# Rotated queries from rope rows alone: six query banks instead of eight, and a new order of VectorE's work around them

**Profile.** How to read it: one execution, slowest core, us unless ns; L and a number is a source line. 1 busy time by engine, 2 the same in 40 slices (tenths; PEclk the granted TensorE clock), 3 DMA queues, 4 the chain that set the end, 5 groups by cost and what they waited for, 6 DMA issues and landing times.

```text
span 1470.6 us, 26585 instructions; the slowest of 8 cores (1463.6 to 1470.6 us)
## 1 busy us (share of the span) xinstructions
PE 1348.0 (92%) x8224; PEld 693.7 (47%) x8224; DVE 851.6 (58%) x1526; ACT 692.5 (47%) x1361; POOL 98.2 (7%) x302
## 2 busy tenths in 40 slices
PE   3989999999989999999999999999999899999995
PEld 1544545546444454544644444454554445455462
DVE  0658384472585758265285856638339483844716
ACT  1343635538433462734834354373663436364380
POOL 1010100000001010100101010010000101000000
PEclk9999999999999999999999999999999999999998
DMA  9953123130131413023023222422113232120301
GB/s 170 228 113 112 27 69 69 30 122 2 30 122 30 122 30 122 2 50 101 13 63 84 66 80 34 118 31 78 45 30 122 31 116 28 68 64 1 115 2 58
DMA packets 27926, 102.74 MB, mean 70 GB/s; under 512 B 3472, under 2 KB 3600, under 8 KB 27024
## 3 DMA queue, kind: packets, MB, share of 16 engines
q1 hardware_dynamic: 22176, 78.17, 17.2%
q0 software_dynamic: 5616, 22.87, 10.3%
HBM read 90.35 MB, written 33.55 MB: 84 GB/s over the span
## 4 chain that ended last, share of the span: by engine, by line
PE 72%; DVE 17%; issue 6%; ACT 3%; DMA 1%; DVEq 1%; POOL 0%; ACTq 0%; POOLq 0%
PE pb L301 23%; PE pb L465 14%; PE pb L389 9%; PE pb L430 8%; PE pb L428 8%; PE pb L331 8%; DVE xres L635 4%; DVE xres L639 2%; DMA mats_bf<-cst_mats 1%; ACT pT L538 1%; PE pb L325 1%; DVE xres L732 1%; DVE stats L735 1%; DVE yT L710 1%; DVE yT L721 1%
## 5 line engine op out<-in xcount | busy, mean ns | idle before, releaser
L301 PE MATMUL pb<-xT,w_in_bf 128*128 128x512 bf16 x2432 | 562.2, 382 | 52.7 <-DVE Kn L647 26.4
L301 PEld LDWEIGHTS pb<-xT,w_in_bf 128*128 128x128 bf16 x2432 | 234.8, 98 | 332.0 <-issue 69.2
L538 ACT ACTIVATE pT<-pb 128x512 bf16<-128x512 f32 (+3 forms) x640 | 319.5, 534 | 48.6 <-PE pb L430 28.1
L465 PE MATMUL pb<-w_out_bf,yT 128*128 128x512 bf16 x1024 | 227.5, 381 | 28.7 <-DVE yT L721 28.7
L389 PE MATMUL pb<-Vaug,pT 128*128 128x129 bf16 x2176 | 230.2, 222 | 24.9 <-ACT pT L538 13.1
L389 PEld LDWEIGHTS pb<-Vaug,pT 128*128 128x128 bf16 x2176 | 169.7, 98 | 147.0 <-issue 39.2
L698 DVE RECIPROCAL rs<-pb 128x2 f32<-128x2 f32 x128 | 21.8, 170 | 360.6 <-PE pb L389 358.4
L428 PE MATMUL pb<-qn,Kn 128*128 128x512 bf16 (+3 forms) x640 | 224.1, 350 | 0.0
L430 PE MATMUL pb<-qr,kdup 128*128 128x512 bf16 (+3 forms) x640 | 223.5, 351 | 0.0
L465 PEld LDWEIGHTS pb<-w_out_bf,yT 128*128 128x128 bf16 x1024 | 98.2, 98 | 150.5 <-issue 37.8
L278 POOL TENSOR_SCALAR_AFFINE_SELECT pT<-pT 128x128 bf16<-128x128 bf16 x256 | 76.2, 309 | 1291.7 <-ACT pT L538 1288.5
(11 more groups left out here) (76 smaller groups left out, 1052.3 us busy)
## 6 DMA issues: line engine op xcount, KB each, us to landing
xres<-x SPq DMA_DIRECT2D x64, 512.0 KB, 8.6
out<-xres SPq DMA_DIRECT2D x64, 512.0 KB, 2.7
xT<-x_tr POOLq DMA_DIRECT2D x32, 512.0 KB, 9.2
scrX<-positions SPq DMA_DIRECT2D x16, 256.0 KB, 9.4
w_in_bf<-w_in POOLq DMA_DIRECT2D x2, 1024.0 KB, 43.2
w_out_bf<-w_out POOLq DMA_DIRECT2D x1, 2048.0 KB, 73.6
Vaug<-w_ut SPq DMA_DIRECT2D x1, 2048.0 KB, 17.5
Kn<-w_uq SPq DMA_DIRECT2D x1, 2048.0 KB, 36.2
```

What stands on the lines that cost most here:

```text
L301: m = pe.matmul(banks[bank][:], lhsT=w_in_bf[:, ORDER[i], kc, :], rhs=xT[:, n % 2, kc, :], start=(kc == 0), stop=(kc == 7))
L465: m = pe.matmul(banks[RING[k]][:], lhsT=yT[:, c, tt * 128:(tt + 1) * 128], rhs=w_out_bf[:, c, half * 512:(half + 1) * 512], start=(c == 0) ...
L538: act.activation(out=pT[:, step % 4, c0:TG], in_=banks[s % 4][:, c0:TG], func=AF.Exp, scale=SCALE).then_inc(a_exp, 1)
```

**Old kernel.**

| what | us |
|---|---|
| median of 3 runs | 1474.76 |
| lowest of 3 runs | 1473.44 |
| the profiled execution, own time | 1471.73 |
| its span on the slowest core | 1470.6 |
| TensorE busy | 1348.0 |
| VectorE busy | 851.6 |
| ScalarE busy | 692.5 |

**Task.**

```
h = x @ w_in                  # x_q 512, x_kv 256, k_rope 64, gate_a 512, u_pool 512, gate_b 512
q = (rms_norm(x_q) @ w_uq)    # 4 heads of 128 "nope" + 64 "rope" features
kv = (rms_norm(x_kv) @ w_ukv) # 4 heads of 128 keys + 128 values
q_rope, k_rope = apply_rope(...)       # [t1*cos - t2*sin, t1*sin + t2*cos]
s = q_nope . k_nope + q_rope . k_rope  # then causal softmax, times v
y_a = attention * silu(gate_a)
y_b = pooling mixer(u_pool) * silu(gate_b)   # trailing windows 2/4/8/16
x = layer_norm(alpha * x + concat(y_a, y_b) @ w_out)
```

**Change tried.** Four things are changed together.

- **Queries in six banks.** `w_uq` is laid out as nope of head 0, rope columns of heads 0 and 1, rope of heads 2 and 3, nope of heads 1, 2, 3: 768 columns instead of 1024. MIDDLE has 14 second products, 27 entries instead of 29, and its last four are chunk 17, chunk 18, second 12, second 13. `rope_queries` makes `qr` from a bank of two heads: for each head 64 rows are multiplied by the cosine half and again by the sine half of `tabT`, four instructions for two heads. The sign that the halves' swap needs is in the key: `kdup` rows 64 to 127 hold the key's second half and the negated first half. `roped_key` has six instructions instead of four.
- **VectorE's middle order**: keys 0 and 1 ahead of `finish` 3, keys 2 and 3 behind it, then L675; `rope_queries` of heads 0 and 1 behind `query` 0, those of heads 2 and 3 behind `window` 2; where tg is 0, windows 1 and 0 both come ahead of `query` 2.
- **Around the output**: the multiplication by gate b is moved into the normalising of attention (behind head 2, or head 3 where tg is 0), and `table` is moved behind the four multiplications by gate a.
- **Others**: a small exponential on ScalarE (semaphore `a_dum`) ahead of attention; TensorE's wait for the constant matrices is moved behind the six early chunks of group 0; waits are renumbered.

```diff
-NB = 12
+NS = 14
+NB = 16
+Q_LEFT = {8: 5, 9: 9, 10: 13, 11: 14, 12: 15, 13: 16}
...
-             (SECOND, 12), (SECOND, 13), (CHUNK, 17), (CHUNK, 18), (SECOND, 14), (SECOND, 15)])
+             (CHUNK, 17), (CHUNK, 18), (SECOND, 12), (SECOND, 13)])
...
-            pe.wait_ge(d_mats, 16)
             for i in range(EARLY):
                 early_chunk(0, i)
+            pe.wait_ge(d_mats, 16)
...
                         if s == 0:
-                            pe.wait_ge(v_second, NB * n + 9)
-                            pe.wait_ge(a_chunk, NA * n + act_no(16) + 1)
+                            pe.wait_ge(v_second, NB * n + Q_LEFT[11])
+                            pe.wait_ge(a_chunk, NA * n + act_no(17) + 1)
                         elif s == 3:
-                            pe.wait_ge(a_chunk, NA * n + NA)
+                            pe.wait_ge(v_second, NB * n + Q_LEFT[13])
...
+                act.activation(out=smalls[:, 4:5], in_=smalls[:, 2:3], func=AF.Exp).then_inc(a_dum, 1)
...
-                ve.tensor_tensor(out=kdup[0:64, t0:t0 + TG], in0=scrX[0:64, :], in1=tabu[0:64, :],
+                ve.tensor_tensor(out=kdup[0:32, t0:t0 + TG], in0=scrX[0:32, :], in1=tabu[0:32, :],
+                                 op=ALU.subtract).then_inc(v_kr, 1)
+                ve.tensor_tensor(out=kdup[32:64, t0:t0 + TG], in0=scrX[32:64, :], in1=tabu[32:64, :],
                                  op=ALU.add).then_inc(v_kr, 1)
-                ve.wait_ge(v_kr, 4 * n + 3)
-                ve.tensor_copy(out=kdup[64:128, t0:t0 + TG], in_=kdup[0:64, t0:t0 + TG]).then_inc(v_kr, 1)
+                ve.wait_ge(v_kr, 6 * n + 4)
+                ve.tensor_copy(out=kdup[64:96, t0:t0 + TG], in_=kdup[32:64, t0:t0 + TG]).then_inc(v_kr, 1)
+                ve.tensor_scalar(out=kdup[96:128, t0:t0 + TG], in0=kdup[0:32, t0:t0 + TG], scalar1=-1.0, scalar2=None,
+                                 op0=ALU.mult).then_inc(v_kr, 1)
...
+            def rope_queries(n, pair):
+                bank = banks[bank_of(SECOND, 9 + pair)]
+                ve.wait_ge(p_second, NS * n + 9 + pair + 1)
+                for a in range(2):
+                    rows = bank[64 * a:64 * a + 64, :]
+                    ve.tensor_tensor(out=qr[0:64, 2 * pair + a, :], in0=rows, in1=tabT[0:64, :], op=ALU.mult).then_inc(v_second, 1)
+                    ve.tensor_tensor(out=qr[64:128, 2 * pair + a, :], in0=rows, in1=tabT[64:128, :],
+                                     op=ALU.mult).then_inc(v_second, 1)
...
                 ve.wait_ge(a_rms, 6 * n + 6)
+                key(n, 0)
+                key(n, 1)
+                if n > 0:
+                    finish(n - 1, 3)
+                key(n, 2)
+                key(n, 3)
                 ve.tensor_tensor(out=tabT[:], in0=tabT[:], in1=rinvq[:], op=ALU.mult).then_inc(v_tq, 1)
-                for h in range(4):
-                    key(n, h)
                 ve.wait_ge(v_tq, n + 1)
                 n_win, n_halo = window(n, 3, 0, n_win, n_halo)
                 query(n, 0)
+                rope_queries(n, 0)
                 n_win, n_halo = window(n, 2, 1, n_win, n_halo)
+                rope_queries(n, 1)
                 query(n, 1)
                 if tg == 0:
                     n_win, n_halo = window(n, 1, 2, n_win, n_halo)
+                    n_win, n_halo = window(n, 0, 3, n_win, n_halo)
                 query(n, 2)
-                if tg == 0:
-                    n_win, n_halo = window(n, 0, 3, n_win, n_halo)
                 query(n, 3)
```

More of the change, by code:

```diff
@@ L84, in build_nc @@
     g_cols = din("g_cols", [128, 6])
-    w_uq = din("w_uq", [128, 4, 1024])
+    w_uq = din("w_uq", [128, 4, 768])
     w_ukv = din("w_ukv", [128, 2, 1024])
@@ L187, in build_nc @@
         a_val = sem("a_val")
+        a_dum = sem("a_dum")
         v_pw = sem("v_pw")
@@ L330, in second @@
                     for kc in range(4):
-                        m = pe.matmul(banks[bank][:], lhsT=w_uq_bf[:, kc, (b - 8) // 2, (b % 2) * 128:(b % 2) * 128 + 128],
+                        m = pe.matmul(banks[bank][:], lhsT=w_uq_bf[:, kc, b - 8, :],
                                       rhs=xq_bf[:, kc, :], start=(kc == 0), stop=(kc == 3))
@@ L339, in bank_left @@
                     if kind == CHUNK and i == KR_AT:
[L340 removed]
+                        pe.wait_ge(v_kr, 6 * n + 1)
                     elif kind == CHUNK:
@@ L347, in bank_left @@
                     else:
-                        pe.wait_ge(v_second, NB * n + i - 3)
+                        pe.wait_ge(v_second, NB * n + Q_LEFT[i])
                 elif n > 0:
@@ L580, in prepare_second @@
                 for kc in range(4):
-                    ve.tensor_scalar(out=w_uq_bf[:, kc].rearrange("p h c -> p (h c)"), in0=stg_uq[:, kc, :], scalar1=gcol[:, kc:kc + 1],
+                    ve.tensor_scalar(out=w_uq_bf[:, kc].rearrange("p a c -> p (a c)"), in0=stg_uq[:, kc, :], scalar1=gcol[:, kc:kc + 1],
                                      scalar2=None, op0=ALU.mult).then_inc(v_wuq, 1)
@@ L650, in query @@
             def query(n, h):
-                ve.wait_ge(p_second, 16 * n + 8 + 2 * h + 1)
-                ve.tensor_tensor(out=qn[:, h, :], in0=banks[bank_of(SECOND, 8 + 2 * h)][:], in1=rinvq[:],
+                i = 11 + h - 1 if h else 8
+                ve.wait_ge(p_second, NS * n + i + 1)
+                ve.tensor_tensor(out=qn[:, h, :], in0=banks[bank_of(SECOND, i)][:], in1=rinvq[:],
                                  op=ALU.mult).then_inc(v_second, 1)
-                ve.wait_ge(p_second, 16 * n + 8 + 2 * h + 2)
-                ve.tensor_tensor(out=qr[:, h, :], in0=banks[bank_of(SECOND, 9 + 2 * h)][:], in1=tabT[:],
-                                 op=ALU.mult).then_inc(v_second, 1)
+            def rope_queries(n, pair):
[6 more added lines that the diff above has]
+                                     op=ALU.mult).then_inc(v_second, 1)
             n_win = n_halo = 0
@@ L670, in vector_program @@
                     finish(n - 1, 2)
-                    finish(n - 1, 3)
                 else:
@@ L705, in vector_program @@
                         n_win, n_halo = window(n, 1 - h, 2 + h, n_win, n_halo)
[L707 to L710, removed]
+                    if h == (2 if tg > 0 else 3):
+                        ve.wait_ge(v_pooled, 4 * n + 4)
+                        for g in range(4):
+                            ve.wait_ge(a_chunk, NA * n + act_no(15 + g) + 1)
+                            ve.tensor_tensor(out=yT[:, 4 + g, :], in0=yT[:, 4 + g, :], in1=sgb[:, g, :],
+                                             op=ALU.mult).then_inc(v_yTb, 1)
+                for tt in range(4):
+                    pv = banks[O_BANK[tt]][:].bitcast(BF16)[:, 0:512].rearrange("p (a b) -> p a b", a=4)
+                    ve.wait_ge(p_oT, 4 * n + tt + 1)
+                    ve.tensor_tensor(out=yT[:, 0:4, tt * 128:(tt + 1) * 128], in0=pv, in1=sga[:, :, tt * 128:(tt + 1) * 128],
+                                     op=ALU.mult).then_inc(v_yTa, 1)
                 if tg == NTG - 1:
@@ L716, in vector_program @@
                     table(n + 1)
[L718 to L722, removed]
                 if n == 0:
@@ L758, in _consts @@
         cols[p, 1] = 0.25 if p < 64 else 0.0
-        cols[p, 2] = 6.2831845 if 64 <= p < 96 else -6.2831845
+        cols[p, 2] = -6.2831845
     pc = np.ones((128, 4, HALO), np.float32)
@@ L779, in _laid_out @@
     w_ut = w["w_in"][:, 1344:1856].reshape(1024, 4, 128).transpose(2, 1, 0)
-    head = np.concatenate([np.arange(0, 192), np.arange(160, 192), np.arange(128, 160)])
-    w_uq = w["w_uq"].reshape(4, 128, 4, 192)[:, :, :, head].reshape(4, 128, 1024).transpose(1, 0, 2)
+    heads = np.arange(768).reshape(4, 192)
+    q_columns = np.concatenate([heads[0, :128], heads[:, 128:].reshape(-1), heads[1, :128], heads[2, :128], heads[3, :128]])
+    w_uq = w["w_uq"][:, q_columns].reshape(4, 128, 768).transpose(1, 0, 2)
     w_ukv = w["w_ukv"].reshape(2, 128, 4, 2, 128).transpose(1, 0, 3, 2, 4).reshape(128, 2, 1024)
```

14 lines of the change are left out of this document (7 added, 7 removed).

**Estimate beforehand.** TensorE, busy for 1348.0 of 1470.6 us, was taken as the bound, level with VectorE from output to scores. Terms 40.3 - 4.0 - 1.0 + 5.0 + 1.1 = 41.4 off 1471.73 gave 1430.3, stated as 1432; range 1411 to 1452.

**After the run.** Change in run time: -3.2%.

The changed kernel takes 0.9675 of the time of the one before (95% interval 0.9653 to 0.9697). The profiled execution took 1425.69 us against 1471.73: 46.0 less, where 41.4 was forecast. Executions with a die at a lower clock are left out of the ratios: two of this kernel's, which took 1475.61 and 1486.71, and the profiled one of e9, which is therefore read on its cores 2 to 7.

The account below looks back on a forecast made before the run.

Parts of the forecast that it names:

- Output order: Gate b and table moved: TensorE's wait for L721 goes, 1.95 us a group; VectorE, without slack, gains only 0.83 at `finish` 0.
- Rival B: VectorE slower: rope steps 0.79 apart, residual's evacuation another 0.5 later; 1.2 us a group, 1452 us; chance 0.12.
- Keys: TensorE's middle chunks: wait of 0.70 us left for key 0, new one of 1.26 for key 2; reordering alone gains nothing.
- Rope key and rope queries: VectorE steps changing partitions start 0.71 us apart, not 0.60: `roped_key` takes 3.45, rope queries add 3.3.
- rival A: Rope steps overlap like keys, 0.60 us apart; 12 groups gain 1.0 and four about 1.0: 1416 us; chance 0.18.
- Rival D: Reading PSUM rows 64 to 127 into partitions 0 to 63 costs two passes: 88 us in all, 1519; chance 0.04.
- The window behind L675: On VectorE in group 4, L675 starts at 418.88 us and the window waiting for it at 419.67.
- Scores: For tg > 0 TensorE waits 1.41 us more for query 1; the scores start 2.11 earlier than before.
- Early exponential: ScalarE's table load done ahead of the scores saves TensorE 1.25 us in each of 12 groups; nothing where tg is 0.
- Start: The 24.1 us start-up wait for the constant matrices is worth nothing: TensorE would wait for the pooling weights anyway.
- Clock: TensorE's clock falls after waits of 2.02 and 2.15 us, not 1.65; three groups regain about 1.7 each: 5 us.
- rival C: Three short waits in one stretch, 3.4 us, pull TensorE's clock down, 1.7 each in 12 groups: 1452 us; chance 0.10.

Follow-up runs that it names:

- e9: e8 with windows 1 and 0 behind the normalising of head 2, gate b behind head 3, where tg is 0; 0.9243 of the kernel before.
- e1: Kernel before with only gate b multiplied during attention and the table behind the gates by a; 0.9806 of the kernel before, 28.6 us.
- e3: Changed kernel with the old order of finish 3, the norm factor and the keys; 0.9721 of the kernel before.
- e5: Changed kernel with as many rope instructions, all on partitions 0 to 127 (rotation left wrong); 0.9548 of the kernel before, 18.7 us under the changed kernel.
- e4: Changed kernel without the small exponential ahead of attention; 0.9849 of the kernel before, 0.977 in an execution where no core fell behind.
- e10: Changed kernel with TensorE's wait for the constant matrices ahead of the early chunks again; 0.9683 of the kernel before.
- e2: Changed kernel's six query banks and new rope steps alone, all orders as before, no early exponential; 1.0049 of the kernel before.
- e8: Changed kernel with windows 1 and 0 inside attention in every group, window 2 behind query 3, all keys and norm factor ahead of finish 3; 0.9404 of the kernel before.
- e6: Changed kernel with windows 1 and 0 inside attention in every group; 0.9712 of the kernel before.

**Why the prediction came true, step by step.**

The time and the sign were right, and so were the waits for gate a and for the first exponential, the pace of the rope instructions, and the start. The size of the output order's sequel and the clock were not, and one sign of being wrong that the prediction names came up: the clock fell in groups with tg > 0. That 41.4 lies near 46.0 is in part luck, as 5.8 us too little for the twelve groups stand against 3.1 too much for the clock. The terms, in us of the profiled executions (a group is cut at the starts of its output products; the group's total is the sum of its three parts; the 1.95 of group 0's output stage is counted with group 1, as in the forecast, and so on):

| term | forecast | measured |
|---|---|---|
| 12 groups with tg > 0 | 12 x 3.36 = 40.3 | 12 x 3.84 = 46.1 (mean of groups 2, 7, 9, 11, 13, 14, where the clock fell neither before nor after; 3.51 to 4.35) |
| groups 4, 8, 12 | -4.0 | -1.43 - 1.23 - 0.62 = -3.3 |
| clock in the other groups | 5.0 | 5.7 back in groups 3, 6, 10; 3.8 lost in groups 1, 5 |
| group 0 | -1.0 | -0.7 |
| end | 1.1 | 2.0 |
| sum | 41.4 | 46.0 |

- **Output order: right, and its sequel too dear.** The wait for gate a went whole (e1: 28.6 us in all). But that VectorE needs 12.14 behind it and "has no slack" was wrong. The 3.46 us for two products in its rows was TensorE's pace: each L732 waited for its product. VectorE's own is 3.21 for two (from 381.27 on), 11.39 for the seven, so `finish` 0 came 16.52 behind k = 0 in group 4, as before (16.50), and not 17.62. Rival B's later evacuation didn't happen. This mis-sized term is the prediction's largest, 1.1 us a group.
- **Keys: one wait, not two.** Of the forecast 0.70 for key 0 and 1.26 for key 2, the first vanished and the second was 0.61 to 1.05 idle, which that 1.1 explains. That the key order is worth nothing by itself was right (e3).
- **Rope key and rope queries: right.** 3.45 forecast, 3.45 measured; 0.71 forecast from a single row, 0.70 to 0.73 measured. The sum has eight such steps in place of nine: the one into the second pair is held too. Without the holding the kernel would be 18.7 us faster (e5), where rival A had 16. Rival D is out: 64 rows of a bank into other partitions last 0.69.
- **The window behind L675: mis-sized.** I had it 0.79 us behind L675 (L699 in the changed kernel). It is 1.35 in group 4, the one shown, but 0.99 to 1.00 in every other group from 1 to 15. What holds it for the other 0.2 (0.5 in group 4) stays open; several waits stand between the two, and no run took one out.
- **Scores.** Forecast a wait of 1.41; measured 1.78 + 0.16 in most groups, and 2.13 + 0.16 in groups 1 and 5. Together these misses partly cancel: output to scores was forecast at 48.90 and took 48.66 (group 14) or 48.30 (groups 7, 9 and 11); with tg = 0, 49.46 against 48.87 to 49.23. Then 5.6 to the weighted values against 5.9 to 6.1.
- **Early exponential: right.** 1.25 in 12 groups, nothing in the others (e4). **Start: right** (e10).
- **Clock: the rule wrong, and the size too.** 5.7 us came back in groups 3, 6 and 10, but groups 1 and 5 lost 3.8, so the net is 1.9 and not 5.0. That is rival C in 2 of its 12 groups. I let the clock fall behind waits of 2.02 and not behind 1.79. The second half held: on no core of the changed kernel was a wait of 1.79 followed by a fall. The first didn't: the wait of 2.13 was followed by a fall on cores 3 and 4 and by none on core 0, and in e3 waits of 2.6 to 3.0 mostly by none. The trace of the kernel before could have told: behind the wait of 2.02 in group 3, three cores took 51.11 from output to scores and the other five 49.43. The length of the wait alone doesn't decide; what does is open.
- **The saved matmuls** stood in my sum with 1.73 a group. In e2, which has them and no reordering, they bring 0.7 a group and lose it to the clock: VectorE's chain sets the end of the stage. Only with windows and keys out of that chain (e8) does TensorE set it, and then all of 49.06 - 45.52 = 3.54 is there: 1.73 of matmuls and 1.81 of the key's wait.
- **What the banks were worth here.** The output order (28.6 us, e1) and the early exponential (15.0, e4) make up 43.6 us of a gain of 46.0 (profiled executions) to 47.9 (ratio). So the six banks with the other orders add some 2 to 4 us, hardly more than the interval of 3: an estimate, as no run has the two without the banks. Against e1 the changed kernel gains in group 14 (by 0.3 once the exponential's 1.25 is taken out) and loses where tg is 0 (group 8: 75.87 against 72.56).

**What to carry to other kernels.**

Before you count saved matmuls, walk the other engine's chain through the same stage with the starts of its rows, and ask whether a spacing there is its own or that of the engine it waits for. When two engines run level, the order of the other one's work can be worth more than the work saved on the first (here 28.6 us against some 2 to 4): put what the bound engine waits for first (here keys and queries ahead of windows and layer norm), and give what was moved away a place where nothing behind it is waited for. A moved block is to be checked against every waiter behind it, or the wait only changes its name (e6).

**What the runs showed of the hardware that was not expected.**

- VectorE's independent 512-wide products start 0.60 us apart, and 0.71 apart when the partitions at which operands or output start change; both last 0.68.
- TensorE's clock fell behind waits of 2.0 to 3.0 us in some groups and cores and not in others; behind the 24 waits of 4.0 to 4.5 us of the changed kernel (groups 4, 8 and 12 on eight cores) it fell each time. A fall in the stretch from output to scores cost 1.3 to 2.9 us. e9, with no wait over 1.5 us behind the start, had granted clocks of 0.992 to 0.996 on its cores 2 to 7, the changed kernel 0.977 to 0.984.
